# VectorE makes the whole low part of every weight item, GpSimd none

## What was changed

The list of items whose last quarter GpSimd makes becomes empty, and so does the list of its pieces of the last two items. The loops that use them are unchanged, so VectorE's subtraction covers all 2048 columns, and TensorE waits on VectorE alone. The hidden values' parts stay on GpSimd.

```diff
-POOL_PIECES = [(N_ITEMS - 2, 3), (N_ITEMS - 1, 1)]
+POOL_PIECES = []
...
-SHARED = [*range(FIRST["su"], FIRST["su"] + 6), *range(FIRST["in1"] + 4, N_ITEMS - 2)]
+SHARED = []
```

## The computation

```python
# 512 tokens, D_MODEL 1024, DEPTH 2: layer 0 attention, layer 1 spatial gating
for i in range(DEPTH):
    h = rms_norm(x, mixer_norm_w[i])
    if i % 2 == 0:
        x = x + forgetting_attention(h, attn_w_in[j], attn_b_f[j], attn_w_out[j])
    else:
        x = x + spatial_gating_mixer(h, sgu_w_in[j], ..., sgu_w_out[j])
    x = x + swiglu_ffn(rms_norm(x, ffn_norm_w[i]), ffn_w_in[i], ffn_w_out[i])
return rms_norm(x, final_norm_w)

def spatial_gating_mixer(h, w_in, ln_g, ln_b, w_s, b_s, w_out):
    u, v = split(gelu(h @ w_in), 2)              # 2 x 2048 wide
    vn = layer_norm(v, ln_g, ln_b)               # per token
    mixed = tril(w_s) over each chunk of 128 positions, per group of 128 features, + b_s
    return (u * mixed) @ w_out

def swiglu_ffn(h, w_in, w_out):                  # hidden width 2816
    g, u = split(h @ w_in, 2)
    return (silu(g) * u) @ w_out
```

## The kernel as it stood

| | TensorE | VectorE | ScalarE | GpSimd | clock | DMA share, GB/s |
|---|---|---|---|---|---|---|
| whole span, busy us | 408.8 | 344.3 | 308.0 | 163.7 | | mean 252 GB/s |
| 280 to 300 us | 14.38 | 19.90 | 13.26 | 11.50 | 0.91 | 0.97, 342 |
| 300 to 320 us | 20.00 | 18.81 | 16.14 | 15.39 | 1.00 | 0.97, 338 |
| 360 to 380 us | 16.99 | 17.07 | 16.58 | 13.97 | 0.98 | 1.00, 345 |
| 380 to 400 us | 16.49 | 13.01 | 12.58 | 19.68 | 0.83 | 0.89, 313 |
| 400 to 420 us | 16.47 | 14.22 | 13.68 | 19.76 | 0.91 | 0.92, 309 |
| 420 to 440 us | 15.16 | 15.70 | 14.32 | 19.76 | 1.00 | 0.48, 163 |

### One profiled run, no edit

The page is one execution under the profiler, slowest core; times in us unless marked ns, Lnnn a source line. Parts: engine busy times, 40 slices in busy tenths (PEclk is TensorE's granted clock), DMA queues, the critical chain, the costliest instruction groups (busy, mean ns, idle before and its releaser), DMA issues.

```text
span 461.0 us, 5095 instructions; the slowest of 8 cores (456.9 to 461.0 us)
## 1 busy us (share of the span) xinstructions
PE 408.8 (89%) x1890; PEld 327.6 (71%) x1890; DVE 344.3 (75%) x325; ACT 308.0 (67%) x334; POOL 163.7 (36%) x106
## 2 busy tenths in 40 slices
PE   5995999999999999999999998599497796969684
PEld 4774778888888877888888876477375675858463
DVE  2559537756676488999988879998487885768795
ACT  4565526767746879877776689496296694858561
POOL 2047000220100000000000023686860399999990
PEclk9997999999999999999999999899798897989997
DMA  7999625921300899999999999999499999889300
GB/s 173 275 319 336 218 106 204 314 92 56 127 1 0 300 318 347 344 347 342 344 343 324 329 341 327 356 338 323 180 285 328 362 316 326 302 287 324 116 0 23
DMA packets 19516, 116.34 MB, mean 252 GB/s; under 512 B 2578, under 2 KB 2979, under 8 KB 6436
## 3 DMA queue, kind: packets, MB, share of 16 engines
q1 hardware_dynamic: 18752, 114.89, 73.6%
q10 hardware_dynamic: 740, 1.12, 0.8%
HBM read 115.75 MB, written 0.26 MB: 252 GB/s over the span
## 4 chain that ended last, share of the span: by engine, by line
PE 55%; POOL 20%; DVE 12%; ACT 5%; DMA 3%; issue 2%; SPq 2%; ACTq 0%; DVEq 0%; POOLq 0%
PE bank L1255 13%; PE bank L1257 13%; PE bank L1256 13%; POOL wl L520 7%; DVE wl L887 4%; DMA raw<-w_v 3%; POOL aT L557 3%; PE bank L1389 3%; ACT wh L592 3%; POOL aT L555 3%; POOL sq L472 2%; PE bank L1410 2%; DVE wl L873 2%; PE bank L1411 2%; PE bank L1382 2%
## 5 line engine op out<-in xcount | busy, mean ns | idle before, releaser
L887 DVE TENSOR_TENSOR wl<-raw,wh 128x2048 fp32r<-128x2048 f32 (+1 forms) x76 | 177.1, 2347 | 40.7 <-ACT wh L592 40.4
L592 ACT ACTIVATE wh<-raw 128x2048 fp32r<-128x2048 f32 x76 | 144.4, 1915 | 42.1 <-PE bank L1257 16.0
L520 POOL TENSOR_TENSOR wl<-raw,wh 128x512 fp32r<-128x512 f32 x26 | 47.8, 1856 | 25.7 <-ACT wh L592 25.7
L1257 PE MATMUL bank<-wh,hT 128*128 128x512 f32 x136 | 53.4, 392 | 0.0
L1256 PE MATMUL bank<-wh,hT 128*128 128x512 f32 x136 | 53.2, 391 | 0.0
L1547 PE MATMUL bank<-wh,hT 128*128 128x512 f32 x120 | 51.7, 431 | 0.0
L1546 PE MATMUL bank<-wl,hT 128*128 128x512 f32 x84 | 37.8, 450 | 11.5 <-POOL wl L520 7.4
L499 POOL CAST hT<-hT 128x1024 fp32r<-128x1024 f32 x1 | 3.0, 3032 | 114.9 <-DVE hT L1079 114.9
L1255 PE MATMUL bank<-wl,hT 128*128 128x512 f32 x92 | 37.0, 402 | 1.8 <-DVE wl L887 1.8
L1546 PEld LDWEIGHTS bank<-wl,hT 128*128 128x128 f32 x84 | 17.6, 210 | 19.0 <-POOL wl L520 9.2
L1257 PEld LDWEIGHTS bank<-wh,hT 128*128 128x128 f32 x136 | 25.5, 188 | 5.8
(11 more groups left out here) (250 smaller groups left out, 959.8 us busy)
## 6 DMA issues: line engine op xcount, KB each, us to landing
raw<-w_in SPq DMA_DIRECT2D x30, 1024.0 KB, 10.4
raw<-w_out SPq DMA_DIRECT2D x15, 1024.0 KB, 12.2
raw<-w_so SPq DMA_DIRECT2D x8, 1024.0 KB, 13.1
raw<-w_sv SPq DMA_DIRECT2D x5, 1024.0 KB, 15.6
raw<-w_su SPq DMA_DIRECT2D x5, 1024.0 KB, 18.8
raw<-w_q SPq DMA_DIRECT2D x4, 1024.0 KB, 24.6
raw<-w_ao SPq DMA_DIRECT2D x4, 1024.0 KB, 5.3
raw_hidden<-w_in SPq DMA_DIRECT2D x4, 1024.0 KB, 7.8
```

Of the source, the lines that this page charges most:

```text
L520: nc.gpsimd.tensor_tensor(piece(lo_of(n), 3), piece(raw_of(n), 3), piece(hi_of(n), 3).bitcast(F32), ALU.subtract).then_inc(w_lo_pool, 1)
L592: nc.scalar.activation(hi_of(n), raw_of(n), ACT.Copy).then_inc(w_hi, 1)
L887: nc.vector.tensor_tensor(lo_of(n)[:, c], raw_of(n)[:, c], hi_of(n)[:, c].bitcast(F32), ALU.subtract)\
L1257: return nc.tensor.matmul(out_, a[1], b[0], start=False, stop=stop)
```

## Forecast, written ahead of the run

The prediction took GpSimd's queue, slowed by mutual blocking with VectorE, to bound the second feed-forward layer. Gains of 11.5 us there and 2 us in the gating layer gave 464.1 - 13.5 = 450.6 us, range 445.5 to 458.

## Timing with the edit

New time over old: 0.9599, so faster.

The changed kernel takes 445.7 us (median of four executions: 444.58, 444.68, 446.72 and 464.44); the kernel before took 464.18 in the same series. The ratio is 0.9599, with a 95% interval from 0.9576 to 0.9623: about 18.5 us faster. In the execution of 464.44 us two cores of one die ran at a granted clock of 0.88, and executions of that kind are left out of every ratio and interval here. The profiled execution has a span of 442.9 us on its slowest core, against 461.0.

The account below looks back on a forecast made before the run.

Parts of the forecast that it names:

- That GpSimd's queue set the pace of this layer, largely by mutual blocking: Second feed-forward layer: waits run through GpSimd from 365.95 to 439 us; its quarters take 5.64 or 2.48 us depending on VectorE.
- That VectorE's added quarter is nearly paid by the blocking that goes: Low parts: VectorE alone needs 2289 ns per whole item, only 0.15 us more than three quarters beside GpSimd.
- The gain in the feed-forward layer, forecast 11.5 us: Second feed-forward layer: eleven pairs at 59 us plus seven items at 16 make 75 us against 86.5.
- the pair, put at 5.35 us: Two weight items on VectorE: 4.58 us low parts, 0.28 gating product, 0.5 for two small GpSimd operations.
- the stretch put at 75 us: Second feed-forward layer after the change: eleven pairs, 59 us, and the seven items behind them, 16; before, 86.5.
- The gating layer, forecast 2 us: VectorE's six added quarters cost 3.2 us, but the 3.93 us fold_r operation is no longer held up; net gain 2 us.
- The end, where five VectorE pieces took 8.52 us: Pieces at the kernel's end: their 8.52 us for five counted within the feed-forward layer's 11.5 us gain.
- The transfers, forecast to allow it and to land by 426 us: Weight transfers: about 22.6 MB left at 360 us, at 345 GB/s, land by 426 us and permit the gain.
- The strongest way to the other side, that the blocking belongs to the remaining mix: Blocking stays: VectorE items 2.68 us, pair 6.8 against 6.6, gating pays 3.2 us; kernel ends at 469 us; slower given 0.05.
- The doubt about the clock: Second feed-forward layer: clock at 0.83 to 0.91 in parts; with its lower level more often, part of the gain goes.

## Looking back

### Why the prediction was right, and which of its terms were off

**The main cause.** The kernel became faster by 18.5 us because GpSimd's queue no longer sets the pace of the second feed-forward layer. Its quarters of the low parts, 1.25 us without company, took 1.96 us on average beside VectorE's operations, and they made VectorE's operations longer in turn. Without them VectorE goes through the items without idle time, and a pair of weight items takes 4.88 us instead of 6.54: ten intervals, 16.6 us. That the two engines hold each other up was shown on data that nobody needs: with 27 superfluous GpSimd subtractions put into the changed kernel, awaited for themselves by no engine, it took 478.19 us, more than the 464 before, and VectorE's item took 2967 ns instead of 2340. Of that slowdown 6.0 us were VectorE waiting for GpSimd's delayed operations on the hidden values. The 27 quarters of this layer moved to VectorE alone give a ratio of 0.9625, all of the change 0.9599.

That TensorE had to wait for a second engine is not enough as a cause, and neither is the clock. With the quarters left on GpSimd and the hidden values' parts taken off it, TensorE waited for GpSimd nowhere from 345 us on and was granted a clock of 1.00 from 380 to 440 us, and the kernel still took 462.66 us.

**The time.** The forecast of 450.6 us was 4.9 us too long; 445.7 lies only 0.2 us above the lower end of the stated range, 445.5. The mechanism held; two terms of the sum missed in opposite directions and partly cancelled, the feed-forward layer, which gained 6.6 us more, and the gating layer, whose 2 us did not come.

**That GpSimd's queue set the pace of this layer, largely by mutual blocking: held.** In the kernel before the same 128x128 conversion took GpSimd 284 or 1814 ns, depending on what VectorE did. (The chain of waits runs through GpSimd to 437.0 us; the forecast read 439.) With GpSimd's share cut from 512 to 128 columns the kernel still took 456.5 us, since a 128-column operation that met a VectorE item took 2.37 us instead of 0.45.

The Trainium skill, page "SBUF — State Buffer", section "Who interferes with whom", says that a VectorE instruction with two SBUF inputs contends with a GpSimd instruction that reads SBUF, and that whichever comes first holds the shared port pair while the other fully blocks. The traces agree: with the hidden values' parts taken off GpSimd, VectorE's product of a PSUM bank and one SBUF tensor kept to 276 to 280 ns in all 11 cases, also where it ran inside a GpSimd quarter (386.02 to 386.30 us inside 385.24 to 387.25), while its subtraction of two SBUF tensors of the same 128x128 shape had a median of 1357 ns and a minimum of 292.

**That VectorE's added quarter is nearly paid by the blocking that goes: held, and was still too modest.** Forecast was 0.15 us more per item; whole items beside the small GpSimd operations took 2340 ns against 2139 for three quarters before, 0.20 more, and VectorE's total busy time fell from 344.3 to 341.7 us. Its three quarters had taken 2139 ns on average where 1750 suffice when GpSimd does not meet them. With the quarters left and the hidden values' parts taken off GpSimd, each quarter that met VectorE cost it 0.90 to 1.06 us, while making the quarter itself costs it 0.54 us.

**The gain in the feed-forward layer, forecast 11.5 us: this term was mis-sized; it measured 18.1.** Three things are in it. The first is the pair, put at 5.35 us. It settled at 4.77, and the eleven pairs took 53.4 us instead of 59 (VectorE's starts from 365.44 to 418.82). VectorE's timeline of one such pair in the kernel after:

```profile
387.71 2.37 DVE L887 TENSOR_TENSOR wl<-raw,wh 128x2048 fp32r<-128x2048 f32 x1
390.01 0.28 DVE L1203 TENSOR_TENSOR a<-bank,sg 128x128 f32<-128x128 f32 x1
390.21 2.35 DVE L887 TENSOR_TENSOR wl_spare<-raw_spare,wh 128x2048 fp32r<-128x2048 f32 x1
392.48 2.37 DVE L887 TENSOR_TENSOR wl<-raw,wh 128x2048 fp32r<-128x2048 f32 x1
```

From start to start it is 2.30 + 0.20 + 2.27 = 4.77 us. Without GpSimd two items and the product take 2.21 + 2.21 + 0.20 = 4.62 by their starts. So the two small GpSimd operations cost VectorE 0.15 us per pair, where 0.5 had been charged, about two thirds of their own duration (0.28 + 0.46 us alone). Another 0.24 us per pair come from adding durations (2.29, 0.28) where consecutive operations overlap by 0.08 us in the profile: their distance from start to start is what adds up.

The second is a count: from 363.98 to 450.5 us the kernel before makes 28 items and not 29, since VectorE made its part of the first shared item at 361.54 us. So there are six items behind the pairs and not seven; they took 14.1 us instead of 16. Against these 7.5 us the sum left out that VectorE starts about 1.9 us after ScalarE (365.44 against 363.51 us): the stretch put at 75 us took 69.4. The third is outside that stretch: it began 0.5 us earlier, and what follows it was 0.5 us shorter.

**The gating layer, forecast 2 us: this step failed.** It rested on VectorE's small operation on fold_r, held up by three GpSimd quarters, and that operation did what was said: it takes 0.26 us instead of 3.92, and TensorE starts 4.7 us earlier (291.2 against 295.9). About 1 us of this is not the change: in the run in which only the two pieces moved, the operation on fold_r also starts 1 us earlier than in the kernel before (290.91 against 291.90) and still takes 3.92. But the next link is GpSimd's normalisation of v, which TensorE's mixing needs. It starts at 297.37 instead of 302.11 and takes 9.70 us instead of 8.10, so it ends only 3.1 us earlier. GpSimd's timeline before (one line) and after (two):

```profile
302.11 8.10 POOL L530 TENSOR_SCALAR v<-v,lncol,rstd 128x512 f32<-128x512 f32 x2
```

```profile
297.37 9.70 POOL L530 TENSOR_SCALAR v<-v,lncol,rstd 128x512 f32<-128x512 f32 x2 [6.31 <-DVE rstd L895]
318.99 4.15 POOL L538 TENSOR_TENSOR mix<-mix,offset 128x512 f32<-128x512 f32 x2 [11.92 <-ACT offset L810]
```

Behind it the addition to mix starts 0.4 us earlier, at 318.99 against 319.38, and the fold of the residual at the layer's end no earlier. Single profiles place these moments to about 1 us only: in the run with only the pieces moved that fold starts at 347.3 us. With the gating layer changed alone the kernel took 463.85 us, ratio 0.9989 (0.9973 to 1.0004), and the same 9.71 us on v. An estimate that follows a chain must also ask what the next link waits for. What of the rest of the head start went to the lower clock (0.83 from 300 to 320 us against 1.00) was not separated.

**The end, where five VectorE pieces took 8.52 us: counted inside the sum, and that held.** All eight pieces now take 4.89 us; with the two GpSimd pieces alone moved to VectorE the kernel gained 1.6 us.

**The transfers, forecast to allow it and to land by 426 us: they allowed it, but landed 3 to 4 us later.** They ran at a share of 1.00 from 380 to 420 us, at 330 and 348 GB/s where 345 had been put. In steps of 1.1 us from 400 to 443 the kernel after moved (GB/s):

```profile
GB/s 320 389 389 343 335 358 320 358 343 381 366 290 297 343 358 358 366 373 305 290 137 116 353 404 383 373 166 19 0 0 0 0 0 0 0 0 0 0 204 40
```

The stream ends in the 28th step, at about 430 us, and ScalarE waited 2.3 us in all for weights near the end. It ended there in the kernel before, too (354 GB/s from 425 to 430 us, 7 from 430 to 435). The change took its 18 us out of the time behind the last transfer, which fell from about 31 to 13 us; a faster split of the weights would now gain little in this layer unless the transfers end earlier. That last point is an inference, no run tested it.

**The strongest way to the other side, that the blocking belongs to the remaining mix: did not occur.** The GpSimd operations that remain are longer themselves (2.16 and 2.21 us on average for work of 0.29 and 0.46), but TensorE never waits for them and they cost VectorE 0.15 us per pair. **The doubt about the clock** went the other way: with TensorE busy all 20 of 20 us, the granted clock stood at 1.00, the level of 2.4 GHz, from 380 to 420 us.

### What to carry to other kernels

Before giving an engine's work in part to another one, compare what the first loses by the company with what it is spared: here VectorE was spared 0.54 us per quarter and lost about 1 us whenever the quarter met it, and GpSimd's operation stretched to the length of VectorE's. A smaller share helped by 8 of the 18.5 us only, since the wait is per operation and not per element. An operation whose duration in the rows has two values (0.45 and 2.37 us for one shape) is a sign of such a lock. Add up distances between starts, not durations, count the items in the timeline, and follow the chain one link beyond the one that the change shortens.

### What was not expected of the hardware

A blocked GpSimd operation can be nearly free for the engine that blocks it: in the changed kernel its two 128x128 operations, 0.28 and 0.46 us long alone, stretched to 2.35 and 2.39 us in ten of eleven pairs, yet delayed VectorE by 0.15 us per pair together. The larger 128x512 operation, 1.25 us alone, delayed it by 0.90 to 1.06 us where the quarters had been left on GpSimd.

The Trainium skill, page "SBUF — State Buffer", section "SBUF: two separate sides", says that the shared port pair is held for the whole instruction. Here VectorE's delay is shorter than GpSimd's instruction in both sizes, by about 0.2 us: 0.08 for the conversion of 0.28 us, 1.06 for the quarter of 1.25. Where VectorE's product with one SBUF input, 0.20 us from start to start, stood between the two, the delay was shorter still: 0.06 for the operation of 0.46 us and 0.90 for the quarter. So most of the instruction does count, and 0.2 us of it do not appear; the measurement decides, as far as a profile whose GpSimd spans are rough can. Which part of a GpSimd instruction holds the port was not measured by itself.
